# First mixer of a two-block model: attention values held stationary, all input tiles right behind the first scores, row loads through four ring places

**Profile.** The page is one execution under the profiler, slowest core; times in us unless marked ns, Lnnn a source line. Parts: engine busy times, 40 slices in busy tenths (PEclk is TensorE's granted clock), DMA queues, the critical chain, the costliest instruction groups (busy, mean ns, idle before and its releaser), DMA issues.

```text
span 2371.1 us, 21494 instructions
## 1 busy us (share of the span) xinstructions
PE 2064.0 (87%) x7609; PEld 981.9 (41%) x7609; DVE 1157.1 (49%) x2847; ACT 656.1 (28%) x1829; POOL 598.2 (25%) x516
## 2 busy tenths in 40 slices
PE   7999999777787888999777777779989999999998
PEld 2455655232333335655223233334445544444443
DVE  2333766766676655676676666544434311111111
ACT  2232333323332322333332332331432201000001
POOL 0001335444444441444444444430000000000000
PEclk9999999999999999999999999999999999999999
DMA  8586999999999996999999999996313499999996
GB/s 362 200 377 280 378 419 418 420 419 421 415 407 418 410 418 262 386 420 420 420 421 421 417 409 420 414 389 262 138 70 119 174 383 428 428 426 427 427 427 261
DMA packets 98210, 861.45 MB, mean 363 GB/s; under 512 B 11283, under 2 KB 11411, under 8 KB 12853
## 3 DMA queue, kind: packets, MB, share of 16 engines
q0 software_dynamic: 73728, 536.90, 55.0%
q1 hardware_dynamic: 24372, 323.14, 32.8%
HBM read 858.96 MB, written 1.05 MB: 363 GB/s over the span
## 4 chain that ended last, share of the span: by engine, by line
PE 55%; DMA 27%; DVE 8%; ACT 4%; issue 3%; POOL 2%; another core or an unknown queue 0%; POOLq 0%; SPq 0%; DVEq 0%; ACTq 0%
DMA arena<-in_experts,arena 19%; PE bank L2025 16%; PE bank L2377 16%; PE bank L2728 9%; DMA ring<-in_experts,arena 6%; PE bank L2774 4%; DVE arena L1492 3%; PE bank L2738 2%; DMA arena<-in_w_up 2%; POOL arena L702 2%; ACT arena L932 2%; PE bank L2153 1%; PE bank L2671 1%; ACT arena L927 1%; POOL ring L702 1%
## 5 line engine op out<-in xcount | busy, mean ns | idle before, releaser
L2377 PE MATMUL bank<-arena 128*128 128x512 f32 x1040 | 492.2, 618 | 128.6 <-ACT arena L932 128.6
L2377 PE MATMUL bank<-ring,arena 128*128 128x512 f32 x1008 | 464.5, 604 | 110.7 <-ACT arena L932 110.5
L702 POOL DMA_INDIRECT arena<-in_experts,arena x260 | 300.4, 1155 | 668.1 <-PE bank L2377 344.2
L1492 DVE SCALAR_TENSOR_TENSOR arena<-arena,h 128x1024 f32<-128x1024 f32 x260 | 318.5, 1225 | 227.6 <-DMA arena<-in_experts,arena 224.3
L1492 DVE SCALAR_TENSOR_TENSOR ring<-ring,h 128x1024 f32<-128x1024 f32 x252 | 308.8, 1226 | 217.5 <-DMA ring<-in_experts,arena 214.4
L702 POOL DMA_INDIRECT ring<-in_experts,arena x252 | 297.6, 1181 | 317.7 <-PE bank L2377 275.9
L2377 PEld LDWEIGHTS bank<-arena 128*128 128x128 f32 x1040 | 193.0, 195 | 406.5 <-issue 203.7
L2377 PEld LDWEIGHTS bank<-ring,arena 128*128 128x128 f32 x1008 | 182.7, 190 | 373.3 <-ACT arena L932 189.0
L923 ACT ACTIVATE arena<-arena 128x2 f32<-128x2 f32 x256 | 52.1, 203 | 831.6 <-DVE arena L1492 443.4
L2025 PE MATMUL bank<-ring,hT 128*128 128x512 f32 (+2 forms) x544 | 224.9, 570 | 9.6 <-DVE arena L1759 4.8
L2728 PE MATMUL bank<-ring,arena 128*64 128x512 f32 x768 | 223.5, 592 | 2.1 <-ACT arena L1125 1.2
(11 more groups left out here) (435 smaller groups left out, 1768.4 us busy)
## 6 DMA issues: line engine op xcount, KB each, us to landing
ring<-in_w_gate SPq DMA_DIRECT2D x32, 2048.0 KB, 18.3
ring<-in_mod_w SPq DMA_DIRECT2D x20, 2048.0 KB, 12.1
arena<-in_w_up SPq DMA_DIRECT2D x16, 2048.0 KB, 21.4
arena<-in_w_down SPq DMA_DIRECT2D x16, 2048.0 KB, 15.8
ring<-in_w_up SPq DMA_DIRECT2D x16, 2048.0 KB, 16.7
ring<-in_w_down SPq DMA_DIRECT2D x16, 2048.0 KB, 11.5
ring<-in_w_in SPq DMA_DIRECT2D x9, 2048.0 KB, 7.7
ring<-in_peer_w_q SPq DMA_DIRECT2D x8, 2048.0 KB, 11.3
```

The lines of the kernel that those rows point to most:

```text
L702: pool.indirect_dma_start(out=gslot(l, n), out_offset=None, in_=a["experts"], in_offset=bass.IndirectOffsetOnAxis(ap=idx_all[:, t, at:at + ...
L1492: ins = v.scalar_tensor_tensor(out=row, in0=row, scalar=1.0, in1=h[:, t], op0=ALU.mult, op1=ALU.mult, accum_out=act[:, t, HEAD * hh + k:HE ...
L2377: ins = pe.matmul(bank[2 * t + c][:, :], diag[:, PER * (j % 2) + k], row[:, 512 * c:512 * c + 512], start=j % (GROUPS // NT) == 0 and k == ...
```

**Timings so far.**

| | us |
|---|---|
| median of three runs (2373.07 to 2382.91) | 2378.32 |
| the profiled execution's own time | 2372.94 |
| its span, first to last instruction | 2371.1 |
| TensorE busy in the span | 2064.0 (87%) |
| VectorE busy | 1157.1 (49%) |
| ScalarE busy | 656.1 (28%) |
| bytes moved | 861.45 MB, mean 363 GB/s |

**Reference program.**

```python
def attn_gmlp_mixer(h, hc, w_in, w_out, sink, w_s, b_s, row, col, need_ctx_out):
    q, k, v, ua, va = split_proj(h @ w_in)
    ...
    attn = window_attention(q, k, v, kc, vc, sink)
    mix = chunk_gmlp(ua, va, w_s, b_s)
    y = jnp.concatenate([attn, mix], axis=-1) @ w_out
```

**Change tried.** It rewrites the first mixer's attention values, the places of the input tiles, and the ring places of the row loads.

- Tiles 4 to 7 of the input projection stand directly behind the first scores, in banks 3, 5, 4 and 6, without a wait for each other's evacuation; three scores of iteration 1 stand between tiles 5 and 6.
- Rows 4 to 14 go through all four ring places in turn: 2, 3, 1, 0, and again.
- VectorE's `weights1(it)` divides the weights by their sums before they are transposed: four operations of 128 x 512 in SBUF per iteration. `turn1` waits for them. `out1` is gone.
- `values1(it)` replaces the 16 `value1`: the 64 shared value columns are stationary, and the weights of two heads (256 columns) stream past. Eight matmuls per iteration, the two value heads in the upper and the lower half of bank 6. It stands at the end of its iteration and waits for all four copies.
- The result comes out already transposed. ScalarE's `heads_out` copies it to `hT`; only the gated half of `mixcat` is transposed (eight transposes). The rows of the output projection's weights are permuted on the host to fit.
- On ScalarE the gelu moves up between the second and the third batch of exponentials, and `heads_out(0)` stands ahead of that third batch; `gmlp_sums` on VectorE is split by token tile.

```diff
-IN_BANK = (4, 5, 6, 4, 3, 3, 3, 3)
+IN_BANK = (4, 5, 6, 4, 3, 5, 4, 6)
...
-        pT = m1(2, 4, P)
+        pT = m1(4, 2, 2, P)
...
-        stream("rows", [mod_row(r) for r in range(15)], lambda r: ("modp", 4 + r + 1), (0, 0, 1, 0, 1, 0, 2, 1, 0, 2, 1, 0, 3, 2, 1))
+        stream("rows", [mod_row(r) for r in range(15)], lambda r: ("modp", 4 + r + 1), (0, 0, 1, 0, 2, 3, 1, 0, 2, 3, 1, 0, 2, 3, 1))
...
-            sp.wait_ge(S["turned"], turned("tcat", 4))
+            sp.wait_ge(S["cat_turned"], NT)
...
-                    if k >= 2:
-                        act_.wait_ge(S["a_pv"], k - 1)
-                    act_.activation(flat(pT[:, k % 2]), bank[4 + k % 2][:, :], ACT.Copy).then_inc(S["a_pt_ev"], 1)
-
+                    if k >= 4:
+                        act_.wait_ge(S["a_pv"], k // 4)
+                    act_.activation(pT[:, :, k % 2, k % 4 // 2], bank[4 + k % 2][:, :].rearrange("p (k t) -> p k t", k=4),
+                                    ACT.Copy).then_inc(S["a_pt_ev"], 1)
+
+            def heads_out(t):
+
+                act_.wait_ge(S["a_pv"], 2 * t + 2)
+                act_.activation(hT[:, 0:4, P * t:P * t + P], bank[6][:, :].rearrange("p (k t) -> p k t", k=4),
+                                ACT.Copy).then_inc(S["heads_ev"], 1)
...
+            in_out(4)
             exps1(0)
-            in_out(4)
+            in_out(5, 6, 7)
             turned1_out(0, 1, 2, 3)
             exps1(1)
-            in_out(5)
+            act_.wait_ge(S["pin1_ev"], 8)
+            for t in range(NT):
+                act_.activation(proj[:, t, 768:1792], proj[:, t, 768:1792], ACT.Gelu_apprx_tanh).then_inc(S["gelu1"], 1)
             turned1_out(4, 5, 6, 7)
+            heads_out(0)
             exps1(2)
-            in_out(6, 7)
-            turned1_out(8, 9)
-            act_.wait_ge(S["pin1_ev"], 8)
-            for t in range(NT):
-                act_.activation(proj[:, t, 768:1792], proj[:, t, 768:1792], ACT.Gelu_apprx_tanh).then_inc(S["gelu1"], 1)
-            turned1_out(10, 11)
+            turned1_out(8, 9, 10, 11)
             exps1(3)
-            turned1_out(12, 13, 14, 15)
             act_.wait_ge(S["gmlp_v"], 1)
             act_.activation(gst[:, 2], gst[:, 1], ACT.Sqrt).then_inc(S["g_rt"], 1)
+            turned1_out(12, 13, 14, 15)
+            heads_out(1)
...
-            transposes_out("tcat")
+            for t in range(NT):
+                act_.wait_ge(S["cat_turned"], t + 1)
+                act_.activation(hT[:, 4:8, P * t:P * t + P], bank[t][:, :].rearrange("p (k t) -> p k t", k=4),
+                                ACT.Copy).then_inc(S["cat_ev"], 1)
...
+            def gmlp_sums(t):
+
+                v.wait_ge(S["gelu1"], t + 1)
+                link(v.tensor_reduce(mu[:, t], va[:, t], AX, ALU.add))
+                link(v.tensor_scalar(mu[:, t], mu[:, t], 1.0 / 64, None, ALU.mult))
+                link(v.tensor_tensor(va[:, t], va[:, t], bc(mu[:, t], 2, 64), ALU.subtract))
+                link(v.tensor_tensor(sq, va[:, t], va[:, t], ALU.mult))
+                link(v.tensor_reduce(var[:, t], sq, AX, ALU.add))
+                if t:
+                    v.tensor_scalar(gst[:, 1], gst[:, 1], 1.0 / 64, EPS, ALU.mult, ALU.add).then_inc(S["gmlp_v"], 1)
...
-            def out1(it):
-
-                t = it // 2
-                ast = asts[it % 2]
+            def weights1(it):
+
+                sc1, ast = scs[it % 2], asts[it % 2]
                 v.wait_ge(S["a_exp"], 5 * it + 5)
                 link(v.tensor_tensor(ast[:, 4], ast[:, 4], ast[:, 3], ALU.add))
                 link(v.reciprocal(ast[:, 5], ast[:, 4]))
-                v.wait_ge(S["a_pv"], 4 * it + 4)
-                heads = mixcat[:, t, 0:512].rearrange("p (j a d) -> p a j d", j=2, a=4)
-                v.tensor_tensor(heads[:, 2 * (it % 2):2 * (it % 2) + 2],
-                                bank[6][:, 256 * (it % 2):256 * (it % 2) + 256].rearrange("p (a j d) -> p a j d", a=2, j=2),
-                                bc(by_pair_out(ast[:, 5]), 3, 64), ALU.mult).then_inc(S["attn_o"], 1)
+                for p in range(4):
+                    v.tensor_scalar(sc1[:, p], sc1[:, p], ast[:, 5, p:p + 1], None, ALU.mult).then_inc(S["a_p"], 1)
 
             softmax1(0)
+            weights1(0)
             softmax1(1)
-            out1(0)
+            weights1(1)
             softmax1(2)
-            out1(1)
             v.wait_ge(S["in_mbias"], 48)
             v.wait_ge(S["modp"], 12)
             v.tensor_tensor(mrows, bank[7][:, :], mbias, ALU.add).then_inc(S["rows_made"], 1)
+            gmlp_sums(0)
+            weights1(2)
             softmax1(3)
-            gmlp_sums()
-            out1(2)
+            gmlp_sums(1)
+            weights1(3)
             gmlp_scaled()
-            out1(3)
             gmlp_out()
...
-                    elif k > 4:
-                        pe.wait_ge(S["pin1_ev"], k)
...
-                pe.wait_ge(S["a_exp"], 5 * it + p + 1)
+                pe.wait_ge(S["a_p"], k + 1)
+                if k < 2:
+                    pe.wait_ge(S["pin1_ev"], (7, 6)[k])
                 if k >= 2:
                     pe.wait_ge(S["a_pt_ev"], k - 1)
                 for b in range(4):
                     ins = pe.transpose(tile(bank[4 + k % 2], b), tile(scs[it % 2][:, p], b), ident)
                 ins.then_inc(S["a_pt"], 1)
 
-            def value1(k):
-
-                it, p = k // 4, k % 4
-                j = head_of(it, p)[1]
-                pe.wait_ge(S["a_pt_ev"], k + 1)
-                if it:
-                    pe.wait_ge(S["attn_o"], it)
-                vals = [proj[:, b, 640 + 64 * j:704 + 64 * j] for b in range(NT)]
-                vals += [kvc[:, b, 128 + 64 * j:192 + 64 * j] for b in range(NT)]
-                at = 256 * (it % 2) + 64 * p
-                accumulate(bank[6][:, at:at + 64], [(pT[:, k % 2, b], vals[b]) for b in range(4)]).then_inc(S["a_pv"], 1)
+            def values1(it):
+
+                pe.wait_ge(S["a_pt_ev"], 4 * it + 4)
+                if it == 0:
+                    pe.wait_ge(S["pin1_ev"], 8)
+                elif it >= 2:
+                    pe.wait_ge(S["heads_ev"], 1)
+                for b in range(4):
+                    for j in range(2):
+                        val = proj[:, b, 640 + 64 * j:704 + 64 * j] if b < NT else kvc[:, b - NT, 128 + 64 * j:192 + 64 * j]
+                        ins = pe.matmul(bank[6][64 * j:64 * j + 64, 256 * (it % 2):256 * (it % 2) + 256], val, pT[:, b, j],
+                                        start=b == 0, stop=b == 3, skip_group_check=True)
+                ins.then_inc(S["a_pv"], 1)
...
-            in_tiles(4)
+            in_tiles(4, 5)
+            scores1(1, 0, 1, 2)
+            in_tiles(6, 7)
             row_parts(2, 3)
-            between = {(1, 1): 6, (1, 3): 7, (2, 1): 10, (2, 3): 11, (3, 1): 13, (3, 3): 14}
+            between = {(0, 1): 4, (0, 3): 5, (1, 1): 6, (1, 3): 7, (2, 0): 8, (2, 1): 9, (2, 2): 10, (2, 3): 11, (3, 1): 12, (3, 2): 13,
+                       (3, 3): 14}
             for it in range(4):
-                if it < 3:
+                if 0 < it < 3:
                     scores1(it + 1, 0, 1, 2)
                 turn1(4 * it)
                 if it < 3:
...
                 for p in range(4):
                     if p < 3:
                         turn1(4 * it + p + 1)
-                    value1(4 * it + p)
                     if (it, p) in between:
                         row_parts(between[it, p])
-                if it == 0:
-                    in_tiles(5)
-                    row_parts(4, 5)
-                elif it == 1:
-                    in_tiles(6)
-                    row_parts(8)
-                    in_tiles(7)
-                    row_parts(9)
-                elif it == 2:
-                    row_parts(12)
+                values1(it)
...
-            transposes("tcat", mixcat, "attn_o", per=2)
-            pe.wait_ge(S["attn_o"], 4)
+            for t in range(NT):
+                for q in range(4):
+                    ins = pe.transpose(tile(bank[t], q), tile(mixcat[:, t], 4 + q), ident)
+                ins.then_inc(S["cat_turned"], 1)
```

More of the change, by code:

```diff
@@ L65 @@
 NORMS = ["n1_0", "nctx", "n2_0", "n1_1", "n2_1", "nf1", "nmix", "nffn", "nf2"]
-TURNS = ["t1_0", "tctx", "tcat", "t2_0", "t2_1", "tmix", "tzy", "tffn"]
+TURNS = ["t1_0", "tctx", "t2_0", "t2_1", "tmix", "tzy", "tffn"]
 NORM_ORDER = [(name, t) for name in NORMS[:5] for t in range(NT)]
@@ L832, in turned1_out @@
                     act_.wait_ge(S["a_pt"], k + 1)
-                    if k >= 2:
-                        act_.wait_ge(S["a_pv"], k - 1)
-                    act_.activation(flat(pT[:, k % 2]), bank[4 + k % 2][:, :], ACT.Copy).then_inc(S["a_pt_ev"], 1)
+                    if k >= 4:
[7 more added lines that the diff above has]
+            in_out(4)
             exps1(0)
-            in_out(4)
+            in_out(5, 6, 7)
             turned1_out(0, 1, 2, 3)
             exps1(1)
-            in_out(5)
```

(38 more changed lines are left out.)

**Estimate beforehand.** The prediction took an unbroken train of row loads as the bound: row 14 at 176.3 + 15.15 + 1.7 - 0.6 puts the projection at 192.55 us, 2.3 later; added to the 2378.32 median, 2380.6 us, range 2370 to 2390.

**Effect.** New time over old: 1.0024, so close to no change.

The changed kernel takes 2382.9 us (median of 22 runs, 2377.05 to 2388.32) against 2377.9 for the kernel before beside it (22 runs, 2372.85 to 2382.91): ratio 1.0024, 95% interval 1.0017 to 1.0032, some 5 us more. The forecast was 2.3 us more, in a range of 2370 to 2390 us.

What follows compares the result with a forecast made beforehand.

Steps and rivals of the forecast that it cites:

- The projection's start: Output projection behind the mixer: predicted at 192.55 us against 190.27, 2.3 us later, moving everything behind it equally.
- that rival: Value products: halves do not overlap, 3.65 instead of 1.7 us, giving 2385.1 us; chance 0.10 shared with dear scalings.
- The stall: Iteration 2: TensorE stands from 148 to 152 us for the scaled weights; about 1.5 us more before iteration 3's last score.
- The train: Unbroken row loads on DMA, 5.05 us each; row 14 lands at 176.3 us, 2.5 us later than before.
- The tail: Row 14 to the output projection: 15.15 us before, +1.7 for the last value product, -0.6 for fewer transposes.
- the margin: Load 12 behind row 8: could land at 164.8 us, its turn is 166.2, so 1.4 us of stall growth costs nothing.
- the scalings' dear end: Scalings in iteration 2 at 0.69 instead of 0.42 us: up to some 2 us more stall, about 1 us reaching the end.
- in the train's shadow: Ahead of row 14: a clock fall there was to cost nothing, since TensorE waits some 5 us for row 14 anyway.
- The rival: TensorE's clock falls while it waits; in the tail each us at half clock costs half a us, at most 2395.6; chance 0.10.
- a stall over 5.5 us with a gap in the DMA share behind it: Iteration 2: named beforehand as one of the signs that the prediction was wrong.
- 3.4 us for half clock: Part of the range's upper end of 2390 us: some 7 us of the tail at half clock.
- the 7.6 of work counted as freed: TensorE work in the mixer: 13.4 us of old value products minus 6.8 for the new, plus 1.0 for dropped transposes.

Runs made afterwards that it cites:

- row 8 first: Changed kernel with row 8 used ahead of iteration 2's first transpose instead of behind it; ratio 1.0007 to the kernel before.
- all but the early start: Changed kernel with row 8 ahead of iteration 2's first transpose, third exponentials ahead of heads_out(0), row 14 behind the last value product; ratio 1.0001 to the kernel before.
- the filler: Changed kernel plus four matmuls nobody reads in front of iteration 2's first transpose; ratio 1.0014 to the kernel before.
- the five versions with row 8 behind the stall: Changed kernel, and it with one of: third exponentials earlier, row 14 behind last product, unread matmuls, rows 2 and 3 earlier; ratios 1.0024, 1.0012, 1.0013, 1.0014, 1.0026.
- all four moves: Changed kernel with row 8 and third exponentials earlier, row 14 behind the last product, rows 2 and 3 between tiles 4 and 5 (places reordered); ratio 0.9978 to kernel before.
- the old places: Changed kernel with only the ring places of the kernel before restored; ratio 1.0070 to the kernel before.
- exponentials first: Changed kernel with iteration 2's third batch of exponentials ahead of heads_out(0) on ScalarE; ratio 1.0012 to the kernel before.

**Why the prediction was right in kind and short in size.**

**What held.** The projection's start decides: from there to the first gather it takes 38.1 us (193.33 to 231.41), 38.0 before. The value product takes 1.88 to 1.90 us (I had 1.7), so its halves overlap and that rival falls. A scaling takes 0.42 us, as taken; VectorE's row in order of time:

```profile
149.88 1.68 DVE L1407 TENSOR_SCALAR arena<-arena 128x512 f32<-128x512 f32 x4
```

The trace agrees here with the rule of the Trainium skill, "VectorE: DVE Perf Modes", section "The perf-mode tier table (the rule you actually need)", that the prediction weighed: four scalings in 1.68 us are at the price of the 0.424 copy. The stall came where it was expected: TensorE stands from 48.3 to 52.4 behind tile 4 (forecast 48.0 to 52.0), then 1.20 us before the last score (1.5). The train runs nearly as forecast when no place holds it: row 14 at 75.65 and 75.69 with row 8 first and in the run with all but the early start, against 76.3. The tail is 16.52 us, against 16.25.

**The step that failed** is the margin: "So this stall costs nothing as long as it grows by no more than 1.4 us". Two things were wrong with it. The first is that the work behind the stall was priced at full clock. Row 8 was to be used by 157.4, 57.4 behind tile 4; it was used by 60.43, 3.0 later. 2.6 of these are the clock, shown by the filler. I had priced the scalings' dear end against this margin but not the clock, although the rows showed a half-clock stretch behind a wait. Of the clock I wrote "A fall ahead of row 14 would be in the train's shadow". That holds for work whose place isn't needed soon (row 11 in the run without the early start) and fails for row 8, whose place the train needs next. The rival put the fall's price in the tail, where the clock of the changed kernel stayed at 1.00; the fall came some 20 us ahead of row 14, and reached the end through a ring place.

The second is that the margin was not there. I had counted 7.3 us for load 12 and 5.05 for each of the two behind it, 17.4 us from row 8's end to row 14; the five versions with row 8 behind the stall took 18.3 to 18.4. And the unbroken train ended at 75.65, not at 76.3. So row 8 had to be used by about 75.65 - 18.35 = 57.3 (an estimate from these runs), which is where I expected it, and not 1.4 later. This is why 2.5 of the clock's 2.6 us reached the end. It also shows in the prediction's own signs: it gave a stall over 5.5 us with a gap in the DMA share behind it as a sign of being wrong, and the gap came behind waits of 4.12 + 1.20 = 5.3 us.

So the 5.06 us in the trace are 1.9 that the unbroken train and the longer tail cost (92.17 - 90.25, with row 8 first; the forecast was 2.3), 2.5 for the clock through row 8's place, and 0.6 for the stall itself, which the margin should have covered. With the filler the projection starts at 92.77, close to the forecast's 192.55 - 100.02 = 92.53, but in part by luck: there row 14 is still held by row 8's place and not by the train. That the time lies in the range is luck too as far as the clock goes: the range has 3.4 us for half clock, but in the tail.

What the change frees on TensorE can be had, but only with a train that starts earlier and isn't broken: the version with all four moves, where TensorE waits little, gains 5.45 us, beside the 7.6 of work counted as freed.

Of the clock rule in the Trainium skill, "TensorE: Matmul & The Clock Gate", section "HAM oscillation — how this bites in real kernels", the runs bear out a fall behind waits with little work between them, in iteration 2. That the tail would be the slow one they bear out only with the old places, by 1.6 us; in the changed kernel the tail kept 1.00.

**What to carry to other kernels.**

Where an engine's work frees the buffers of a full DMA queue, ask of each wait not only what it delays on that engine but which place comes free late and which load stands next for it; a margin of a us or two should be priced with the engine at half clock behind the wait, and with a train that has to start again (18.3 us for three loads here, where the sum of single ones gave 17.4). A train of loads has two ends: starting it earlier brings nothing while a place in its middle is late, and freeing that place brings nothing past the train's own rate, so moves that measure nothing alone can be worth 5 us together. Work whose input has landed and whose buffer is wanted belongs in front of the wait, not behind it.

**What the runs showed of the hardware that was not expected.**

The length of a wait does not say whether the clock falls. It fell behind 1.00 and 1.20 us (exponentials first) and behind 2.27 and 1.20; it stayed at 1.00 behind 2.98 us for row 14 in the changed kernel; 2.97 us for row 11 was followed by a row at half clock (3.41 us). With TensorE kept at work for 3.70 us of the wait it stayed. What decides between these stays open.

The work ahead of tile 4 is the same in all twelve kernels, and yet it reached tile 4 at 98.0 us in some executions and at up to 104.0 us in others; a stretch must be measured from its own start.
